# Router of a mixture of experts: raw rows turned before the norm, router weights stationary in column groups, choice by logits, first gathering ahead of the branch

### Which function is being tuned?

```python
def hierarchical_moe(h, w_group, b_group, w_expert, b_expert, w_gate, w_up, w_down):
    # Top-1 group then top-2 experts within the group; gate = p_group * renormalised p_expert.
    bsz, seq, d = h.shape
    t = h.reshape(-1, d)
    g_prob = jax.nn.softmax((t @ w_group + b_group).astype(jnp.float32), axis=-1)
    g_p, g_idx = lax.top_k(g_prob, 1)
    e_logits = (t @ w_expert + b_expert).astype(jnp.float32).reshape(-1, N_GROUPS, EXPERTS_PER_GROUP)
    e_logits = jnp.take_along_axis(e_logits, g_idx[:, :, None], axis=1)[:, 0]
    e_prob = jax.nn.softmax(e_logits, axis=-1)
    e_p, e_idx = lax.top_k(e_prob, TOPK_IN_GROUP)
    weights = g_p * e_p / jnp.sum(e_p, axis=-1, keepdims=True)
    expert_id = g_idx * EXPERTS_PER_GROUP + e_idx
    combine = jnp.sum(jax.nn.one_hot(expert_id, N_EXPERTS, dtype=jnp.float32) * weights[..., None], axis=1)
    out = jnp.zeros(t.shape, jnp.float32)
    for e in range(N_EXPERTS):
        hid = jax.nn.silu(t @ w_gate[e]) * (t @ w_up[e])
        out = out + combine[:, e:e + 1] * (hid @ w_down[e])
    return out.astype(h.dtype).reshape(bsz, seq, d)

# in first_block:
    x = x + hierarchical_moe(rms_norm(x, ffn_norm[l]), ...)
```

### What does the change do?

Raw rows of `x_rows` are transposed as soon as they are added up, into four banks of their own, and copied by ScalarE (three halves) and VectorE (one) into `raw_t`. The router's weights are multiplied once with the norm's gain and padded to 32 columns (`router_g`); they are stationary in four column groups of the array, each of which takes two of the eight blocks of rows, and the raw rows move. The result, copied to SBUF as `router_rows`, is summed over the groups and transposed by a product with a constant (`pick_experts`); the norm's factor is applied with the bias, on reading. ScalarE makes the normed rows and, later, `ht`. Group and experts are chosen by logits, and the weights of the two experts are worked out with one exponential behind the choice. Places and counts are two products in two banks; the first pair's lists are made before the weights, and the first gathering stands ahead of the branch. Of the declarations the diff is cut.

```diff

     flip = [0]
-    def transposes(step, blocks, reader, width=P):
-
-        flip[0] += 1
-        bank = k.bank_of[step] = use("T%d" % (flip[0] % 2), *reader)
+    def transposes(step, blocks, reader, width=P, bank=None):
+
+        if bank is None:
+            flip[0] += 1
+            bank = "T%d" % (flip[0] % 2)
+        bank = k.bank_of[step] = use(bank, *reader)
         for n, block in enumerate(blocks):
             mm = nc.tensor.transpose(bank[0:width, P * n:P * n + P], block, k.ident)
         mm.then_inc(k.turned.sem, k.turned.step(*step))
...
     for t in range(TT):
-        turn_normed("moe", t)
-    pe.wait_ge(k.router_loaded, 64)
-    bank = k.bank_of["router",] = gemm_bank(k.routed)
-    for t in range(TT):
-        wait(k.ht_ready, "moe", t, 1)
-        for c in range(KT_D):
-            mm = nc.tensor.matmul(bank[:, 20 * t:20 * t + 20], tile_of_h(c, 2 + t), k.router_w[:, c, :],
-                                  start=(c == 0), stop=(c == KT_D - 1))
-    mm.then_inc(k.gemm_done.sem, k.gemm_done.step("router"))
+        wait(k.x_added, "xo", 1, t)
+        for half in range(2):
+            transposes(("raw", t, half), [k.x_rows[:, t, P * c:P * c + P] for c in range(4 * half, 4 * half + 4)],
+                       (k.raw_ready, t, half) if (t, half) != (1, 1) else (k.raw_ready_dve, t, half), bank="%s%d" % ("TS"[t], half))
+    wait(k.router_scaled)
+    for t in range(TT):
+        bank = k.bank_of["router rows", t] = gemm_bank(k.rows_copied, t)
+        for half in range(2):
+            wait(k.raw_ready if (t, half) != (1, 1) else k.raw_ready_dve, t, half)
+        for c in range(2):
+            for group in range(4):
+                mm = nc.tensor.matmul(bank[32 * group:32 * group + 32, 0:P], k.router_g[:, 2 * group + c, :],
+                                      k.raw_t[:, 2 * group + c, P * t:P * t + P], start=(c == 0), stop=(c == 1),
+                                      skip_group_check=True)
+        mm.then_inc(k.gemm_done.sem, k.gemm_done.step("router rows", t))
+    bank = k.bank_of["router",] = use("O0", k.routed)
+    for t in range(TT):
+        wait(k.rows_copied, t)
+        nc.tensor.matmul(bank[:, 20 * t:20 * t + 20], k.router_rows[:, P * t:P * t + P], k.pick_experts, start=True, stop=True)\
+            .then_inc(k.gemm_done.sem, k.gemm_done.step("router", t))
+    for t in range(TT):
+        wait(k.moe_rows, t)
+        for half in range(2):
+            transposes(("moe", t, half), [k.xn[:, t, P * c:P * c + P] for c in range(4 * half, 4 * half + 4)],
+                       (k.moe_ht, t, half), bank="%s%d" % ("TO"[t], half))
     wait(k.picked)
     bank = k.bank_of["places",] = gemm_bank(k.places_read)
-    nc.tensor.matmul(bank[:, 0:16], k.before, k.selected[:, 0, :], start=True, stop=True)
-    nc.tensor.matmul(bank[:, 16:32], k.before, k.selected[:, 1, :], start=True, stop=False)
-    nc.tensor.matmul(bank[:, 16:32], k.ones, k.selected[:, 0, :], start=False, stop=True)
-    nc.tensor.matmul(bank[:, 32:48], k.ones, k.selected[:, 0, :], start=True, stop=False)
-    nc.tensor.matmul(bank[:, 32:48], k.ones, k.selected[:, 1, :], start=False, stop=True)\
+    both = k.selected.rearrange("p t e -> p (t e)")
+    nc.tensor.matmul(bank[:, 0:32], k.before, both, start=True, stop=False, skip_group_check=True)
+    nc.tensor.matmul(bank[:, 16:32], k.ones, k.selected[:, 0, :], start=False, stop=True, skip_group_check=True)\
         .then_inc(k.gemm_done.sem, k.gemm_done.step("places"))
-
-    for bank in sorted(readers):
-        wait(readers[bank][0], *readers[bank][1])
-    readers.clear()
+    bank = k.bank_of["counts",] = gemm_bank(k.counts_read)
+    nc.tensor.matmul(bank[:, 0:16], k.ones, k.selected[:, 0, :], start=True, stop=False)
+    nc.tensor.matmul(bank[:, 0:16], k.ones, k.selected[:, 1, :], start=False, stop=True)\
+        .then_inc(k.gemm_done.sem, k.gemm_done.step("counts"))
+
     gate_bank, up_bank, down_banks, list_banks, sum_banks = (k.all_banks[0], k.all_banks[1], k.all_banks[2:4],
                                                              k.all_banks[4:6], k.all_banks[6:8])
...
                                           wt[:, c, 512 * half:512 * half + 512], start=(c == 0), stop=(c == 3))
                 mm.then_inc(k.moe_down, 1)
+    for bank in ("S0", "S1"):
+        wait(readers[bank][0], *readers[bank][1])
+    pe.wait_ge(k.pair_lists, 1)
+    gather()
+    for bank in sorted(readers):
+        wait(readers[bank][0], *readers[bank][1])
+    readers.clear()
     crowded = read_crowded(pe, k)
     with pe.If(crowded == 0):
-        pe.wait_ge(k.pair_lists, 1)
-        gather()
         turn_lists(0)
         expert_pair(0, True, False)
         with pe.Fori(1, N_EXPERTS // 2 - 1) as p:
...
             h_part(0, t, half, k.ctx_h[:, t])
         activate(k.h_hi[:, :, P * t:P * t + P], k.ctx_h[:, t], ACT.Copy).then_inc(k.h_high.sem, k.h_high.step(0, t))
-    wait(k.route_diff, "group")
-    activate(k.route_ge, k.route_ge, ACT.Exp).then_inc(k.route_exp.sem, k.route_exp.step("group"))
-    wait(k.route_diff, "expert")
-    activate(k.route_ee, k.route_ee, ACT.Exp).then_inc(k.route_exp.sem, k.route_exp.step("expert"))
+    for t, half in ((0, 0), (0, 1), (1, 0)):
+        wait(k.turned, "raw", t, half)
+        activate(k.raw_t[:, 4 * half:4 * half + 4, P * t:P * t + P],
+                 k.bank_of["raw", t, half].rearrange("p (c t) -> p c t", c=4), ACT.Copy)\
+            .then_inc(k.raw_ready.sem, k.raw_ready.step(t, half))
+    for t in range(TT):
+        wait(k.gemm_done, "router rows", t)
+        activate(k.router_rows[:, P * t:P * t + P], k.bank_of["router rows", t][:, 0:P], ACT.Copy)\
+            .then_inc(k.rows_copied.sem, k.rows_copied.step(t))
+    for t in range(TT):
+        wait(k.rstd_ready, "moe", t)
+        activate(k.xn[:, t, :], k.x_rows[:, t, :], ACT.Copy, scale=k.ss[:, t:t + 1]).then_inc(k.moe_rows.sem, k.moe_rows.step(t))
+    wait(k.route_diff)
+    activate(k.route_e, k.route_e, ACT.Exp).then_inc(k.route_exp.sem, k.route_exp.step())
+    for t in range(TT):
+        for half in range(2):
+            wait(k.turned, "moe", t, half)
+            for c in range(4 * half, 4 * half + 4):
+                at = COLS["ffn_norm"] + c
+                ins = activate(k.ht[:, c, TOK + P * t:TOK + P * t + P], k.bank_of["moe", t, half][:, P * (c % 4):P * (c % 4) + P],
+                               ACT.Identity, scale=k.cols[:, at:at + 1])
+            ins.then_inc(k.moe_ht.sem, k.moe_ht.step(t, half))
     def expert(e, first):
         for pair in range(2):
...
+    dve.wait_ge(k.router_loaded, 64)
+    then(v.memset(k.router_g, 0.0))
+    v.tensor_tensor(k.router_g[:, :, 0:20], k.router_w, col("ffn_norm", 0, 8).unsqueeze(2).to_broadcast([P, KT_D, 20]), ALU.mult)\
+        .then_inc(k.router_scaled.sem, k.router_scaled.step())
     half_low(("xv", 1, "s0"), ("xv", 1, "s1"))
...
         add_part("xo", 0, t)
     add_part("xo", 1, 0)
     wait(k.x_added, "xo", 1, 0)
-    norm("moe", 0, k.x_rows[:, 0, :])
+    row_squares_of("moe", 0, k.x_rows[:, 0, :], 0)
     add_part("xo", 1, 1)
     wait(k.x_added, "xo", 1, 1)
     row_squares_of("moe", 1, k.x_rows[:, 1, :], 1)
-    ht_out("moe", 0, TOK, col("ffn_norm", 0, 8))
-    row_scaled_of("moe", 1, k.x_rows[:, 1, :], 1)
-    ht_out("moe", 1, TOK + P, col("ffn_norm", 0, 8))
+    wait(k.turned, "raw", 1, 1)
+    v.tensor_copy(k.raw_t[:, 4:8, P:2 * P], k.bank_of["raw", 1, 1].rearrange("p (c t) -> p c t", c=4))\
+        .then_inc(k.raw_ready_dve.sem, k.raw_ready_dve.step(1, 1))
     def bc(ap, n):
...
         then(v.tensor_reduce(rm, eq, X_AXIS, ALU.max))
         then(v.tensor_tensor(out, eq, bc(rm, 4), ALU.is_equal))
-    wait(k.gemm_done, "router")
-    dve.wait_ge(k.router_loaded, 64)
-    v.tensor_tensor(lg, k.bank_of["router",][:, 0:40].rearrange("p (t n) -> p t n", t=TT),
-                    k.router_b.unsqueeze(1).to_broadcast([P, TT, 20]), ALU.add).then_inc(k.routed.sem, k.routed.step())
+    wait(k.gemm_done, "router", TT - 1)
+    for t in range(TT):
+        wait(k.rstd_ready, "moe", t)
+        ins = v.scalar_tensor_tensor(out=lg[:, t, :], in0=k.bank_of["router",][:, 20 * t:20 * t + 20], scalar=k.ss[:, t:t + 1],
+                                     in1=k.router_b, op0=ALU.mult, op1=ALU.add)
+    ins.then_inc(k.routed.sem, k.routed.step())
     wait(k.routed)
-    ge = k.route_ge.rearrange("p (t e) -> p t e", t=TT)
-    ee = k.route_ee.rearrange("p (t e) -> p t e", t=TT)
     then(v.tensor_reduce(gmax, lg[:, :, 0:4], X_AXIS, ALU.max))
-    v.tensor_tensor(ge, lg[:, :, 0:4], bc(gmax, 4), ALU.subtract).then_inc(k.route_diff.sem, k.route_diff.step("group"))
-    wait(k.route_exp, "group")
-    then(v.tensor_reduce(gsum, ge, X_AXIS, ALU.add))
-    then(v.reciprocal(gsum, gsum))
-    then(v.tensor_tensor(gp, ge, bc(gsum, 4), ALU.mult))
-    then(v.tensor_reduce(gbest, gp, X_AXIS, ALU.max))
-    first_best(gp, gbest, goh)
+    first_best(lg[:, :, 0:4], gmax, goh)
     for t in range(TT):
```

(111 more changed lines are left out.)

### What did one profiled run look like?

How to read it: one execution, slowest core, us unless ns; L and a number is a source line. 1 busy time by engine, 2 the same in 40 slices (tenths; PEclk the granted TensorE clock), 3 DMA queues, 4 the chain that set the end, 5 groups by cost and what they waited for, 6 DMA issues and landing times.

```text
span 1843.7 us, 22259 instructions
## 1 busy us (share of the span) xinstructions
PE 1686.4 (91%) x8706; PEld 1251.6 (68%) x8706; DVE 838.0 (45%) x1523; ACT 608.3 (33%) x1023; POOL 504.5 (27%) x288
## 2 busy tenths in 40 slices
PE   7899987899998999999999999899989997999897
PEld 6785876434344776787667887578767784688676
DVE  6564643222213736403465242564576605454453
ACT  3421441000001325311564133551233522543452
POOL 0220000000003441013630344222334334625534
PEclk9999997899999999999999999999999998899999
DMA  6662545599995240022102224611325031142522
GB/s 248 232 218 91 173 158 230 208 394 411 395 411 208 92 137 2 24 61 94 69 1 69 69 92 162 227 69 46 124 75 180 32 114 51 69 137 92 205 82 91
DMA packets 90658, 269.21 MB, mean 146 GB/s; under 512 B 5568, under 2 KB 9920, under 8 KB 83904
## 3 DMA queue, kind: packets, MB, share of 16 engines
q1 hardware_dynamic: 90560, 267.85, 39.8%
HBM read 266.79 MB, written 1.05 MB: 145 GB/s over the span
## 4 chain that ended last, share of the span: by engine, by line
PE 79%; DVE 10%; ACT 4%; issue 3%; POOL 2%; DMA 1%; POOLq 0%; DVEq 0%; SPq 0%; ACTq 0%
PE bank L389 11%; PE bank L391 11%; PE bank L390 11%; PE bank L745 6%; PE bank L497 6%; PE bank L894 5%; PE bank L474 3%; PE bank L765 3%; PE bank L430 2%; PE bank L431 2%; PE bank L432 2%; PE bank L988 2%; PE bank L990 2%; PE bank L989 2%; PE bank L720 2%
## 5 line engine op out<-in xcount | busy, mean ns | idle before, releaser
L389 PE MATMUL bank<-split_ring,h_hi 128*128 128x512 f32 (+2 forms) x896 | 346.9, 387 | 13.3 <-DVE h_lo L1549 5.1
L391 PE MATMUL bank<-split_ring,h_lo 128*128 128x512 f32 (+2 forms) x896 | 343.3, 383 | 0.0
L390 PE MATMUL bank<-split_ring,h_hi 128*128 128x512 f32 (+2 forms) x896 | 343.3, 383 | 0.0
L2357 POOL TENSOR_TENSOR split_ring<-weights_qt_kt,split_ring 128x2048 fp32r<-128x2048 f32 (+2 forms) x38 | 163.6, 4307 | 471.4 <-ACT split_ring L1034 451.0
L1034 ACT ACTIVATE split_ring<-weights_qt_kt 128x2048 fp32r<-128x2048 f32 (+2 forms) x86 | 159.5, 1857 | 175.3 <-DMA weights_qt_kt<-in_w_in 102.4
L389 PEld LDWEIGHTS bank<-split_ring,h_hi 128*128 128x128 f32 x896 | 170.2, 190 | 46.9 <-DVE h_lo L1549 6.0
L390 PEld LDWEIGHTS bank<-split_ring,h_hi 128*128 128x128 f32 x896 | 170.5, 190 | 31.3 <-issue 0.5
L391 PEld LDWEIGHTS bank<-split_ring,h_lo 128*128 128x128 f32 x896 | 170.2, 190 | 31.8
L2324 POOL TENSOR_TENSOR small<-small 128x1 f32<-128x1 f32 (+3 forms) x53 | 55.4, 1045 | 349.7 <-DVE small L1514 167.4
L497 PEld LDWEIGHTS bank<-const,probs 128*128 128x128 f32 x608 | 69.3, 147 | 110.3 <-ACT probs L1034 76.0
L497 PE MATMUL bank<-const,probs 128*128 128x128 f32 x608 | 104.9, 294 | 42.2 <-ACT probs L1034 22.4
(11 more groups left out here) (303 smaller groups left out, 2880.9 us busy)
## 6 DMA issues: line engine op xcount, KB each, us to landing
weights_qt_kt<-in_w_in SPq DMA_DIRECT2D x72, 1024.0 KB, 5.2
weights_qt_kt<-in_w_up_flat SPq DMA_DIRECT2D x16, 2048.0 KB, 11.6
weights_qt_kt<-in_w_down_flat SPq DMA_DIRECT2D x16, 2048.0 KB, 11.4
weights_qt_kt<-in_w_gate_flat SPq DMA_DIRECT2D x16, 2048.0 KB, 8.5
weights_qt_kt<-in_w_ada SPq DMA_DIRECT2D x12, 2048.0 KB, 8.0
weights_qt_kt<-in_w_br SPq DMA_DIRECT2D x12, 1024.0 KB, 7.5
weights_qt_kt<-in_w_kv SPq DMA_DIRECT2D x8, 1024.0 KB, 5.1
weights_qt_kt<-in_w_out SPq DMA_DIRECT2D x8, 1024.0 KB, 5.1
```

What stands on the lines that cost most here:

```text
L389: nc.tensor.matmul(out, h_hi, w_hi[:, c, :], start=(kt == 0), stop=False)
L390: nc.tensor.matmul(out, h_hi, w_lo[:, c, :], start=False, stop=False)
L391: mm = nc.tensor.matmul(out, h_lo, w_hi[:, c, :], start=False, stop=(kt == KT_D - 1))
L2357: g.tensor_tensor(k.split_ring[:, slot, 0:n], k.pool6[:, slot * SLOT:slot * SLOT + n], k.split_ring[:, slot, HALF:HALF + n].bitcast(F32), ...
```

### What were the times without the change?

| what | value |
|---|---|
| median of 3 runs | 1844.1 us (1841.78 to 1845.18) |
| profiled execution, its own time | 1845.52 us |
| span of its trace | 1843.7 us |
| TensorE matmul busy | 1686.4 us, 91% |
| VectorE busy | 838.0 us, 45% |
| ScalarE busy | 608.3 us, 33% |
| DMA queue q1, share of 16 engines | 39.8% |
| chain that ended last | PE 79%, DVE 10%, ACT 4%, issue 3% |

### What happened to the run time?

New time over old: 0.9906, so faster.

The changed kernel takes 1826.07 us (median, 1825.39 to 1827.46) against 1843.6 us before (the median of four executions here, of three in the 1844.1 above): 17.5 us less, ratio 0.9906 with a 95% interval of 0.9889 to 0.9923, which is 14.2 to 20.5 us. The forecast was 1831.5 us, in a range of 1827.5 to 1836.5: the side was right, the gain was larger, and the time lies under the range.

What follows compares the result with a forecast made beforehand. A serial chain before the first expert matmul was taken as the bound: 7.5, 3 and 3.5 us saved, less 1 us or more of branch and 0.5 us of scalings, net 12.5 us, giving 1831.5 us, between 1827.5 and 1836.5.

Steps and rivals of the forecast that it cites:

- the logits: From the end of the cross-attention's output product to the logits' reading: 16 matmuls of 128 columns replace 32, 7.5 us less.
- the other three terms of the chain: After the logits' reading: choice 3 us less, selection to gathering 3.5 us less, gathering to first expert matmul 1.5 us more.
- That a serial chain sets the start of the experts, and that its gain reaches the end whole: Before the first expert matmul at 337.5 us: transposes, copies and tiny VectorE steps set its start; their gain moves the end equally.
- a DMA share of 0.97 in the expert stage: Expert stage: runs at this share, its second weights fetched only after the first gate matmuls, so it moves whole.
- The choice: From the logits' reading at 317.71 us to the selection at 325.23: 23 steps for some 37, about 3 us less.
- the way from the selection to the gathering: Two place matmuls and four list operations ahead of the branch: about 2.5 us in place of 6, 3.5 us less.
- The branch and ScalarE's scalings: Behind the first gathering: branch exposed for 1 us or more, sixteen scalings of about 6.1 us counted as 0.5 us.
- The rival, a half clock that eats the gain: Expert matmuls: late weights and scalings leave TensorE idle, then at half clock, ending about 1850 us; chance of slower 0.02.

### Why was the prediction wrong in size, and right in side and cause?

The main cause of the 17.5 us is a shorter serial chain between the cross-attention and the first expert matmul: from VectorE's add of the first tile's output product to `x_rows` (below, "the add") to that matmul it is 20.98 us in place of 36.08, 15.1 us less. The expert stage passes this on whole: its first matmul starts 16.3 us sooner (1.2 of them from ahead of the add), and the first loads behind the experts are issued at 546.97 in place of 563.26 us, 16.3 sooner too. Over eight kernels whose chain ran from 20.03 to 36.08 us the time less the chain stayed between 1805.0 and 1807.7 us. The forecast had 12.5 us for the chain and nothing outside it. Two steps made it too small: the logits, by 1.7 us, and what the chain doesn't hold, by 2.4 us; the other three terms of the chain add 0.9 us together.

- **That a serial chain sets the start of the experts, and that its gain reaches the end whole: right.** The reason given, a DMA share of 0.97 in the expert stage, was not tested by a run; the experts ran by the same schedule, 218.5 us from their second set of weights to the first loads behind them in both kernels, only earlier.
- **The logits, forecast 7.5 us sooner, came 9.2 us sooner (read 7.08 us after the add in place of 16.29): the term that was mis-sized most.** The forecast set 16 matmuls of 128 columns against 32 matmuls, but the 32 are records of the trace, two for each fp32 matmul: both forms have 16 matmuls and 32 records. What differs is the time of a record. In column groups the 32 records took 1.29 us (0.65 and 0.64 a tile), against 6.85 us before, and the turning of the raw rows left the chain. With the logits put back in their old form the kernel took 1837.0 us, and the chain was 8.3 us longer. Within the 9.2 us, the column groups are worth 1.1: with the product alone in its old form the kernel took 1828.7 us and the logits were read 8.15 us after the add. The clock alone is worth 2.8: with TensorE of the kernel before kept busy by transposes of a constant that nobody reads, the logits were read after 13.49 us, and the kernel took 1839.2 us. The rest is put down to the norm, the second scaling, the gain and two rounds of transposes that left the chain; that is read from the traces and not shown by a run of its own. These parts overlap and don't add to 9.2.
- **The forecast left out the granted clock of this product.** Before, TensorE stood idle 2.94 us for the second tile's normed rows, its clock was 0.50 when they came, and the product took 6.85 us; ahead of the norm, a product of the same shape took 3.72 us at 1.00. That the array falls to 1.2 GHz when TensorE idles and is back at 2.4 GHz when it works on is what the Trainium skill says (TensorE: Matmul & The Clock Gate, "What's actually happening"). These two traces agree: 0.59 and 0.50 in the windows from 307 us before, 1.00 through the same stretch after. Other runs show more than idling: in the kernel before with 7 and 23 transposes of a constant in TensorE's gaps the clock fell to 0.50 at 312 us, under the product, though TensorE had no pause over 0.43 us since 303.7. Why it fell there was not settled.
- **The choice, forecast at 3 us, gave 3.13; the way from the selection to the gathering, forecast at 3.5, gave 3.88: right.** Dependent tiny VectorE operations start 0.20 us apart in both kernels, so steps times 0.2 us was a good price. No run put either of them back alone.
- **The branch and ScalarE's scalings, forecast to cost 1.5 us behind the gathering: wrong, they cost nothing there, and the number came near by luck.** The scalings, put at 6.1 us for sixteen, took 4.22 and were done at 316.5 us, under the gathering, and TensorE's next matmul after it came with no idle. What was lost, 1.12 us, was the gathering itself, 6.39 us in place of 5.28. It starts at a clock of 0.50 in both kernels, and the clock was back at 1.00 some 3.1 us after its start before, and some 5.4 after its start in the changed kernel. How long TensorE had idled ahead doesn't account for it: before, it had idled 7.87 us ahead of the product for the places, and 1.98 in the changed kernel. With that gap filled by transposes of a constant the clock was at 0.50 for about 3.6 us of the gathering, which took 5.44 us, and the first expert matmul came 0.95 us sooner; the time, 1825.5 us, is not clear of noise. With the gathering behind the branch, where it was before, the kernel took 1829.9 us, 3.8 more.
- **The rival, a half clock that eats the gain: it met the gathering and not the experts.** The clock was 1.00 from 320 us on, ahead of the first expert matmul at 321.21, and all that the half clock took back is the 1.12 us above.
- **What the chain doesn't hold, put at nothing by the forecast.** It is 17.5 - 15.1 = 2.4 us; the chain's gain alone would have given 1828.5 us, inside the range, and 15.1 us lies inside the interval of the measured gain (14.2 to 20.5 us). In the profiled executions 2.2 us of it can be pointed at: in the first attention behind the experts the kernel before was granted 0.79 and 0.53 between 690 and 700 us, the changed one 1.00 in the same work, with the same code, and its lead grew from 16.3 to 18.5 us there. It doesn't come of the new logits alone: the kernel before with 3 and 10 transposes of a constant in its chain gained the same 2.2 us at the same place, and took 1840.35 us for a chain of 35.36, 2.5 us less outside the chain than the kernel before. Whether that is chance of an execution or comes of where the stretch falls in time was not settled.

### What carries over to other kernels?

Where a stage waits for a serial chain of short operations, add up the chain's steps with the profile's start times: a step taken off it is worth its length, and what can be started before the last needed value is there (raw rows turned and multiplied ahead of the norm's factor, lists ahead of weights, a gathering ahead of a branch) comes off it too. Price TensorE's part of such a chain at the granted clock of its own stretch, and not at full clock: here a product of one shape took 6.85 us at 0.50, after a pause, and 3.72 at 1.00, without one. Compare records with records and matmuls with matmuls. ScalarE's 4.22 us of scalings beside a gathering of 6.39 us cost nothing here, as they ended first.

### What did the runs show that was not expected?

- Four column groups of 32 columns are quick even in short fp32 products: 16 records of 128 columns in 0.65 us, 0.041 us each, against 0.12 us for a record of 128 columns over the full width (32 in 3.84 us), at a clock of 1.00 both. The Trainium skill gives 2.38 times for three column tiles of 512 columns (TensorE: Matmul & The Clock Gate, "Measured speedup vs the span model"); here four came to about 2.9 times, against records of the full width. How much of that is overlap, and how much that 32 columns of weights are loaded for a record and not 128, no run separates.
- TensorE's way through the last waits and the branch is hidden when a long run of matmuls is under way: the transposes of the lists start at 320.26 us as the gathering ends, where with the branch ahead of it the gathering started 1.3 us after the last scaling had ended.
- Transposes of a constant kept the granted clock up: in the kernel before, 23 of them in 2.67 us held it at 1.00, where an idle TensorE had 0.50. But it then fell in the middle of the product (at 312 us), and with the changed kernel's gap filled in the middle of the gathering (at 314 us), after pauses of at most 0.43 and 0.95 us, so that filling one gap bought less than the whole.
- The first gathering, the same 32 records in all eight kernels, took between 5.26 and 6.39 us, and longer the longer the clock stayed at 0.50 in it: 5.26 us where it was back after some 3.0 us (the changed kernel with its old logits), 5.73 after 4.0 (its router product alone put back), 6.39 after 5.4 (the changed kernel).
